# First feed-forward expansion: sixteen of its 22 weight blocks as seven quarter products

## The chip, the core and the metric

The kernel runs on one core of a Trainium2 chip. The metric is the device time of one launch in microseconds (us). Engines are named as in the profile: PE is TensorE, with PEld for its weight loads, DVE is VectorE, ACT is ScalarE, POOL is GpSimd, SP is SyncE, which here only issues transfers.

## What is computed

A hybrid layer (neighbourhood attention beside a state-space scan, then a feed-forward part with a convolution in its gate) and behind it a second layer with windowed attention and a plain gated feed-forward part. 512 tokens, model width 1024, hidden width 2816, all in float32. The change touches the first feed-forward part:

```python
def conv_glu(h, w_up, conv_w, conv_b, w_down):
    gate, val = jnp.split(h @ w_up, 2, axis=-1)
    gate = depthwise_conv(gate, conv_w, conv_b)
    return (jax.nn.silu(gate) * val) @ w_down

x = x + g1 * (jnp.concatenate([attn, y_ssd], axis=-1) @ w_out)
x = x + g2 * conv_glu(modulate(rms_norm(x, norm2_w), sh2, sc2), ffn_w_up, ffn_conv_w, ffn_conv_b, ffn_w_down)
```

The convolution has three taps along the tokens. The second layer is conditioned by `mod = silu(c) @ ada_w + ada_b` with 1024 x 6144 weights, needed from that layer's first normalisation on. This product does not need the first layer's result, so its work can stand anywhere before.

## The kernel before

Tokens lie along the free axis (512), features along partitions, in chunks of 128. All large weights come as 92 blocks of 128 x 2048 float32 (1 MB): 16 to 37 are the first expansion (`B_UP` = 16), 38 to 48 its output product (`B_DOWN`), 59 to 80 the second expansion (`B_UP2`), 81 to 91 its output. Two raw buffers alternate between even and odd blocks, and so do the split ones.

Every matrix product is made from two rounded parts per operand: high times high, high times low, low times high. So each block passes a chain of engines: SP loads it into `w_raw` (`load_block`, L274), ACT copies the rounded high part to `w_hi` (`high`, L281), POOL subtracts to get `w_lo` in four pieces of 512 (`low`, L290), and PE multiplies (`chunk_products`, L297). ACT may write `w_hi` of block b when PE has finished block b - 2. SP may load block b when the low part of block b - 2 is done. Block 17 has split buffers of its own in the arena ("aside").

A plain block of an expansion holds one gate tile and one value tile of 128 features over all 1024 inputs: 2 x 8 x 3 = 48 matmuls of 512 columns. For a block of the first expansion ("unit" u, block 16 + u) ACT then takes the centre tap with its bias from the gate's bank (L2082), DVE adds the two outer taps (L2435, L2437), ACT applies silu (L2085), and DVE multiplies with the value's bank into `HID` (L2621). Banks alternate between even and odd units.

The conditioning of the second layer is computed by DVE beside the first expansion: its weights are 24 rows of 1 MB in a ring of two (`load_ada`, L267), and `add_ada2` (L2426, two instructions of 128 x 1024, and a small sum, L2431) takes one. Row j may be loaded when row j - 2 is used. Twenty rows stand one after each unit, four beside the output stage.

Each engine has its own instruction list, written out by hand, and works it off in order; a wait holds up everything behind it on that engine. That holds for SP too: a transfer whose wait is not met keeps every later one from being issued.

Twenty of the 22 blocks of the second expansion are multiplied in another way (`Stage`, `seven`). The block is taken as 2 x 2 quarters (two output tiles by two halves of the inputs), the activations as 2 x 2 quarters (two halves of the inputs by two halves of the tokens), and seven products of quarters replace eight, each 4 x 3 matmuls of 256 columns (L1629). Weight sums come from DVE (L2297 and three more lines), high parts from ACT (L1858), low parts from POOL (L1339; products 0, 2, 5, 6) and DVE (L2311; 1, 3, 4). Sums of the activations are made once ahead, by DVE, with their high parts from ACT (L1940) and low parts from DVE (L2382) and POOL. The products are put together by DVE (left gate L2317, third sum L2323, right gate L2328, left value L2332) and POOL (L1348, L1350) with two copies by ACT (L1873); then silu on ACT (L1887) and gate times value on DVE (L2343). The sixth product waits for the third sum, the seventh for the left gate. At the end of the stage the first output block is split in quarters between ACT (L1911) and DVE (L2396).

Of the kernel before, what the change touches and what calls it, by code (L numbers as in the profile page):

```python
# [38 lines left out]
SEVENS, FIRSTS = 20, (B_UP2 + 2,)  # L39
QUARTERED = tuple(b + SEVENS + k for b in FIRSTS for k in range(2))  # L40


def sevens_before(b):
    return sum(min(max(b - first, 0), SEVENS) for first in FIRSTS)
# [52 lines left out]
A_ASIDE = {17: 0, 50: 0, 57: 0, 58: 4096, 90: 8192, 91: 12288}  # L97
# [21 lines left out]
def build(nc, T):  # L119

    es = ExitStack()
    with es:
# [91 lines left out]
        low_chunks_read = sem("low_chunks_read")  # L214
# [111 lines left out]
        def down_products(pe, b, off, gslot, bank_free=None):  # L326
# [16 lines left out]
            for k in range(2):  # L343
                for f in range(4, DC):
                    product(k, f)
            pe.wait_ge(tile_free, bank_free)
            for k in range(2):
                for f in range(4):
                    last = product(k, f)
                last.then_inc(half_used, 1)  # L350
# [108 lines left out]
        def normalise(dve, link, m, src, xn, hb, bank, gain, shift, aside=None, slots=2):  # L459
# [17 lines left out]
        t_sum, t_high, t_low, w_sum, seven_low, seven_snap, seven_sum, seven_more, a21_copied = map(sem, (  # L477
            "t_sum", "t_high", "t_low", "w_sum", "seven_low", "seven_snap", "seven_sum", "seven_more", "a21_copied"))
# [3 lines left out]
        XN2, HB2 = A(A_T, 2, 512), A(A_T + 1024, 2, 512)  # L482
        XRT, XN, turn_sum = A(A_XRT, 4, D), A(A_XN, 4, D), A(A_TURN, 2, D)
# [6 lines left out]
        F_OUT, F_UP, F_QKV, F_UP2 = 24, 32, 76, 88  # L490

# [8 lines left out]
        class Stage:  # L500


            def __init__(self, first, f, order, conv, full, sums, buffers):
                self.first, self.f, self.order, self.conv = first, f, order, conv
                self.used, self.high, self.low = used_after(first - 1), high_after(first - 1), low_after(first - 1)
                self.dve = order * (1 + 3 * SEVENS)
# [15 lines left out]
        up2 = Stage(B_UP2 + 2, 88, 0, False, 11264, 7168, ada[:, :])  # L522
# [709 lines left out]
        def _(sp):  # L1232
# [43 lines left out]
            sp.dma_start(XR, T["x"].rearrange("p (c n) -> p c n", c=DC)).then_inc(x_again, 16)  # L1276
            for u in range(2):
                load_block(sp, B_UP + u)
                load_ada(sp, T["ada2"][u], 24 + u)
            load_block(sp, B_UP + 2)  # L1280
            with sp.Fori(1, 11) as i:
                for u in range(2):
                    load_block(sp, B_UP + 1 + u, 2 * i)
                    load_ada(sp, T["ada2"][bass.ds(u + 2 * i, 1)].rearrange("a p n -> p (a n)"), 24 + u, 2 * i)
# [27 lines left out]
            def load_sevens(b):  # L1312

                for k in range(4):
                    load_block(sp, b + k)
                with sp.Fori(0, 9) as i:
                    for u in range(2):
                        load_block(sp, b + 4 + u, 2 * i, rate=8 * i)

            load_sevens(B_UP2)  # L1320
            load_block(sp, B_DOWN2)
            load_block(sp, B_DOWN2 + 1)
            with sp.Fori(0, 4) as i:
                for u in range(2):
                    load_block(sp, B_DOWN2 + 2 + u, 2 * i)
# [10 lines left out]
        def _(pool):  # L1336
# [8 lines left out]
            def more_sums(st, n, i=0):  # L1345
                pool.wait_ge(seven_snap, 40 * st.order + 2 * n + 2 + 4 * i)
                pool.wait_ge(seven_sum, 80 * st.order + 4 * n + 1 + 8 * i)
                nc.gpsimd.tensor_tensor(st.u4[n % 2], st.gate[n % 2][:, 256:512], st.p5_copy[n % 2], ALU.add).then_inc(seven_more, 1)  # L1348
                pool.wait_ge(seven_sum, 80 * st.order + 4 * n + 2 + 8 * i)
                nc.gpsimd.tensor_tensor(st.value[n % 2][:, 256:512], st.u3[n % 2], st.p5_copy[n % 2], ALU.add).then_inc(seven_more, 1)  # L1350

            def weighed(st, n, i=0):

                pool.wait_ge(tap_silu, 17 + 22 * st.order + n + 2 * i)
# [1544 lines left out]
```

## Time and profile before

| | |
|---|---|
| median of 3 runs | 1325.78 us (1325.70 to 1328.19) |
| the profiled execution's own time | 1324.79 us |
| its span, first to last instruction | 1323.0 us |
| busy: PE, DVE, ACT, POOL | 1273.6, 693.1, 626.9, 631.4 us |
| first expansion, one piece of the chain of waits from 398.50 | 242.08 us |

The span is read from the first to the last instruction; the own time has the launch around it. A share of busy time is a mean over stages, so the stage windows and the timelines of single engines matter here. Times in rows count from the start of the span.

### The profile page before, as it was taken

What the parts mean: (1) busy time and instruction counts of PE and PEld (TensorE: products, weight loads), DVE (VectorE), ACT (ScalarE), POOL (GpSimd) and SP (SyncE); (2) the same over time, 40 slices, a digit from 0 to 9 for tenths busy, and PEclk for the clock granted to TensorE, in tenths of its full rate; (3) what the DMA queues carried; (4) which work ended last, traced back from release to release, by engine and by line L of the source; (5) the groups of instructions that cost most, each with busy time, mean ns of one, the idle gap of its engine ahead of it and who ended that gap; (6) DMA issues with size and microseconds to landing.
All of it is one profiled execution on the core that took longest, in us unless ns stands there. A gap on an engine that the chain in (4) does not pass through costs nothing.

```text
span 1323.0 us, 20093 instructions
## 1 busy us (share of the span) xinstructions
PE 1273.6 (96%) x7184; PEld 1057.2 (80%) x7184; DVE 693.1 (52%) x1309; ACT 626.9 (47%) x1119; POOL 631.4 (48%) x533
## 2 busy tenths in 40 slices
PE   7999999899999999999999989999989999999998
PEld 1688888676777888888888878766869999997886
DVE  2576652668436444443532371587267787773113
ACT  3812555685435333333323454587366655662232
POOL 0235243268243444444665834354608666765561
PEclk9899999999999999999999989899999999999999
DMA  9417548041143555555322421110302223232221
GB/s 390 189 52 273 211 157 169 0 148 46 64 169 117 191 190 190 192 192 196 149 96 97 167 71 64 64 49 33 128 1 96 96 102 121 95 121 102 95 95 64
DMA packets 27405, 166.80 MB, mean 126 GB/s; under 512 B 2976, under 2 KB 5280, under 8 KB 8656
## 3 DMA queue, kind: packets, MB, share of 16 engines
q1 hardware_dynamic: 25328, 151.31, 32.6%
q10 hardware_dynamic: 2016, 14.68, 2.9%
q8 instruction: 38, 0.62, 0.2%
q14 instruction: 23, 0.19, 0.1%
HBM read 163.85 MB, written 6.32 MB: 129 GB/s over the span
## 4 chain that ended last, share of the span: by engine, by line
PE 84%; DVE 6%; ACT 3%; DMA 3%; POOL 2%; issue 2%; SPq 0%; DVEq 0%; ACTq 0%
PE bank L297 39%; PE bank L1629 14%; PE bank L356 12%; PE bank L333 6%; DMA ada_ring<-ada_dram 2%; PE bank L1486 1%; DVE ada_ring L2416 1%; PE bank L1458 1%; PE bank L580 1%; PE bank L594 1%; PE bank L566 1%; DMA w_raw<-w_dram 1%; DVE arena L2481 1%; PE bank L771 1%; PE bank L747 1%
## 5 line engine op out<-in xcount | busy, mean ns | idle before, releaser
L290 POOL TENSOR_TENSOR w_lo<-w_raw,w_hi 128x512 fp32r<-128x512 f32 x240 | 336.1, 1432 | 457.3 <-ACT w_hi L281 457.3
L297 PE MATMUL bank<-h_hi,w_hi 128*128 128x512 f32 x768 | 304.5, 396 | 5.8 <-DVE h_lo L472 4.3
L297 PE MATMUL bank<-h_lo,w_hi 128*128 128x512 f32 x768 | 301.9, 393 | 0.0
L297 PE MATMUL bank<-h_hi,w_lo 128*128 128x512 f32 x768 | 301.5, 393 | 0.0
L281 ACT ACTIVATE w_hi<-w_raw 128x2048 fp32r<-128x2048 f32 x64 | 122.6, 1916 | 210.0 <-PE bank L297 91.0
L297 PEld LDWEIGHTS bank<-h_hi,w_hi 128*128 128x128 f32 x768 | 145.9, 190 | 37.2 <-issue 7.2
L297 PEld LDWEIGHTS bank<-h_hi,w_lo 128*128 128x128 f32 x768 | 145.9, 190 | 31.1
L297 PEld LDWEIGHTS bank<-h_lo,w_hi 128*128 128x128 f32 x768 | 146.0, 190 | 28.9
L1629 PE MATMUL bank<-arena_rounded,w_hi 128*128 128x256 f32 x640 | 112.9, 278 | 0.0
L1339 POOL TENSOR_TENSOR w_lo<-w_raw,w_hi 128x512 fp32r<-128x512 f32 x60 | 78.1, 1304 | 69.0 <-ACT w_hi L1858 67.5
L2609 DVE TENSOR_TENSOR h_lo<-arena,h_hi 128x1024 fp32r<-128x1024 f32 x22 | 32.3, 1480 | 128.8 <-ACT h_hi L2107 123.1
L1629 PEld LDWEIGHTS bank<-arena_rounded,w_hi 128*128 128x128 f32 x640 | 97.4, 189 | 0.0
L2435 DVE SCALAR_TENSOR_TENSOR arena<-bank,params,arena 128x511 f32<-128x511 f32 (+1 forms) x36 | 25.4, 704 | 131.6 <-ACT arena L2082 111.4
L1629 PE MATMUL bank<-arena_rounded,w_lo 128*128 128x256 f32 x320 | 88.5, 277 | 0.0
L356 PE MATMUL bank<-w_hi,h_hi 128*128 128x512 f32 x176 | 68.8, 391 | 2.7 <-DVE w_lo L2396 2.7
L356 PE MATMUL bank<-w_lo,h_hi 128*128 128x512 f32 x176 | 68.5, 389 | 0.0
L356 PE MATMUL bank<-w_hi,h_lo 128*128 128x512 f32 x176 | 68.5, 389 | 0.0
L1629 PE MATMUL bank<-h_hi,w_hi 128*128 128x256 f32 x240 | 67.6, 282 | 0.4 <-DVE ada_ring L2323 0.4
L1629 PE MATMUL bank<-h_hi,w_lo 128*128 128x256 f32 x240 | 67.6, 282 | 0.0
L1629 PE MATMUL bank<-h_lo,w_hi 128*128 128x256 f32 x240 | 67.2, 280 | 0.0
L2426 DVE CUSTOM_DVE_ANT_0 ada_ring<-ada_ring,arena 128x1024 f32<-128x1024 f32 x48 | 62.3, 1335 | 0.0
L1629 PEld LDWEIGHTS bank<-arena_rounded,w_lo 128*128 128x128 f32 x320 | 60.1, 188 | 0.0
(319 smaller groups left out, 2543.7 us busy)
## 6 DMA issues: line engine op xcount, KB each, us to landing
w_raw<-w_dram SPq DMA_DIRECT2D x92, 1024.0 KB, 4.8
ada_ring<-ada_dram SPq DMA_DIRECT2D x30, 1024.0 KB, 4.8
ada_ring<-ada_dram ACTq DMA_DIRECT2D x14, 1024.0 KB, 5.0
arena<-ada_dram SPq DMA_DIRECT2D x4, 1024.0 KB, 10.3
arena<-x_dram SPq DMA_DIRECT2D x2, 2048.0 KB, 11.7
bias_copies<-bias_rows SPq DMA_DIRECT2D x1, 4096.0 KB, 17.4
arena<-bias_copies SPq DMA_DIRECT2D x4, 768.0 KB, 5.8
ada_ring<-rpb_dram SPq DMA_DIRECT2D x16, 128.0 KB, 8.9
```

The costliest lines, as they stand in the source:

```text
L281: nc.scalar.activation(w_hi[b % 2][:], w_raw[b % 2][:], ACT.Copy).then_inc(hi_done, 1)
L290: last = nc.gpsimd.tensor_tensor(w_lo[b % 2][:, part], w_raw[b % 2][:, part], w_hi[b % 2][:, part], ALU.subtract)
L297: last = nc.tensor.matmul(bank[:, :], w[:, ft, k, :], x[:, k, :], start=k == first and m == 0, stop=k == final and m == 2)
L333: last = nc.tensor.matmul(ps[f][:, :], w[:, k, f, :], x[:, 2 * gslot + k, :], start=bank_free is not None and k == 0 and m == 0, stop=False)
L356: last = nc.tensor.matmul(ps[2 * t + h][:, :], x[:, slot + k, part], w[n][:, k, cols], start=start and m == 0, stop=stop and m == 2)
L566: last = nc.tensor.matmul(bank[:, 256 * part:256 * part + 256], q1[rows, j, t * 128:(t + 1) * 128], keys, start=True, stop=True)
L580: last = nc.tensor.transpose(ps[TURN1[u % 2]][:, part], prob1[u % 4][:, part], ident)
L1339: nc.gpsimd.tensor_tensor(st.part[1][p], st.source(n, p), st.part[0][p], ALU.subtract).then_inc(lo_done, 1)
L1629: last = nc.tensor.matmul(product_at[p], w[:, k], x[:, k], start=k == 0 and m == 0, stop=k == 3 and m == 2)
L2426: last = nc.vector.tensor_tensor_reduce(out=src, in0=src, in1=row2, scale=1.0, scalar=0.0, op0=ALU.mult, op1=ALU.add, accum_out=dots[:, 2 ...
L2435: link(nc.vector.scalar_tensor_tensor(out=buf[:, 1:n], in0=src[:, 0:n - 1], scalar=w[:, 0, m], in1=buf[:, 1:n], op0=ALU.mult, op1=ALU.add))
L2609: nc.vector.tensor_tensor(h_lo[:, slot:slot + 2, :], HID[:, chunk, :], h_hi[:, slot:slot + 2, :], ALU.subtract)\
```

## The change

The first expansion's first six blocks (16 to 21) stay plain; blocks 22 to 37 are multiplied by the seven quarter products. `Stage` becomes general in its number of blocks, and the branches for a convolution are used: the centre tap is taken by ACT from the assembled gate in SBUF, the outer taps by DVE from there, silu by ACT a turn later, and gate times value by POOL (`weighed`). Ten of the 24 conditioning rows go into the six plain units (one in units 0 and 5, two in the others), fourteen into the output stage, two after each hidden part. The last turn of a stage is put in another order, in both expansions. The output stage begins with its lower four banks instead of its upper four.

```diff
+PLAIN1, PLAIN2 = 6, 2
+SEVENS = {B_UP + PLAIN1: FC - PLAIN1, B_UP2 + PLAIN2: FC - PLAIN2}
...
+        up1 = Stage(B_UP + PLAIN1, F_UP + 2 * PLAIN1, 0, True, PLAIN1, 6144, 24576, A(24576, 4096))
...
@@ SyncE
             for u in range(2):
                 load_block(sp, B_UP + u)
-                load_ada(sp, T["ada2"][u], 24 + u)
-            load_block(sp, B_UP + 2)
-            with sp.Fori(1, 11) as i:
-                for u in range(2):
-                    load_block(sp, B_UP + 1 + u, 2 * i)
-                    load_ada(sp, ..., 24 + u, 2 * i)
+                load_rows((u,))
+            for u in range(PLAIN1 - 3):
+                load_block(sp, B_UP + 2 + u)
+                load_rows((2 * u + 2, 2 * u + 3))
+            load_block(sp, up1.first - 1)
+            load_rows((ROWS_UP - 2,))
+            load_sevens(up1, range(ROWS_UP - 1, ROWS_UP + 2))
+            load_block(sp, B_DOWN)
             load_block(sp, B_DOWN + 1)
-            for u in range(2):
-                load_block(sp, B_DOWN + 2 + u)
-            for u in range(2):
-                load_ada(sp, T["ada2"][22 + u], 46 + u)
-            with sp.Fori(0, 4) as i:
-                for u in range(2):
-                    load_block(sp, B_DOWN + 4 + u, 2 * i)
+            sp.wait_ge(seven_low, up1.dve + 3 * up1.n + 2)
+            load_block(sp, B_DOWN + 2)
+            load_block(sp, B_DOWN + 3)
+            for b in range(B_DOWN + 4, B_QKV + 1):
+                row = ROWS_UP + 2 + 2 * (b - B_DOWN - 4)
+                load_rows(range(row, min(row + 2, 24)))
+                load_block(sp, b)
...
@@ TensorE
-            tiles(B_UP + 2, F_UP + 4, 9)
-            last_turn(B_UP + 20, F_UP + 40)
+            tiles(B_UP + 2, F_UP + 4, (PLAIN1 - 2) // 2)
+            sevens(up1)
...
@@ ScalarE
-            glu(B_UP, F_UP, True, 1)
+            high(act, B_UP + 2)
+            for u in range(PLAIN1 - 2):
+                plain_center(u)
+                plain_silu1(u)
+                if u:
+                    high(act, B_UP + u + 2)
+                turned_highs(up1, {0: (0, 1), 1: (2, 3)}.get(u, ()))
+            plain_center(PLAIN1 - 2)
+            plain_silu1(PLAIN1 - 2)
+            copy_a21(up1, 0)
+            for p in range(4):
+                high_slot(up1, 0, p)
+            plain_center(PLAIN1 - 1)
+            high_slot(up1, 0, 4)
...
@@ VectorE, last turn of a stage
-                left_gate(st, 19)
...
                 quarter_low(0)
-                third_sum(st, 19)
+                quarter_low(1)
+                left_gate(st, st.n - 1)
+                third_sum(st, st.n - 1)
                 split(0)
-                quarter_low(1)
+                quarter_low(2).then_inc(seven_low, 1)
                 split(1)
-                quarter_low(2)
-                dve.wait_ge(lo_done, low_after(b - 1))
-                quarter_low(3).then_inc(lo_done, 1)
-                right_gate(st, 19)
+                right_gate(st, st.n - 1)
...
@@ VectorE, first expansion
+            turned_sums(up1)
             dve.wait_ge(row2_out, 2)
-            with dve.Fori(0, 10) as i:
-                link.loop(i, 2)
-                gated(0, i)
-                gated(1, i)
-                link.end(10)
...
+            for u in range(PLAIN1 - 1):
+                plain_taps(u)
+                for k in range(2 if u else 1):
+                    add_ada2(row)
+                    row += 1
+                plain_product(u)
+                if u == 0:
+                    first_turned_low(up1)
+            first_sums(up1, 0)
+            last_sums(up1, 0)
+            low_slot(up1, 0, 1)
+            low_slot(up1, 0, 3)
+            plain_taps(PLAIN1 - 1)
+            low_slot(up1, 0, 4)
+            add_ada2(row)
+            plain_product(PLAIN1 - 1)
+            for n in range(up1.n - 1):
+                dve_turn(up1, n)
...
```

`load_rows` calls `load_ada` for each row it is given. A turn of DVE, `dve_turn`, is unchanged: left value of the block before, four weight sums of the next one, `finish` of the block before (the outer taps here, the multiplication L2343 in the second expansion), left gate, a low part, third sum, two low parts, right gate. GpSimd's turn is low part 0, low part 2, `weighed` of the block before (first expansion only), two sums, low parts 5 and 6.

SP's queue from block 16 on, before: a block (`w_raw`) and one row (`ada_ring`) by turns, in a loop that begins with block 19.

```order
L274 DMA w_raw<-w_dram 128x2048 [waits lo_done]
L267 DMA ada_ring<-ada_dram 128x2048 [waits ada_used]
L274 DMA w_raw<-w_dram 128x2048 [waits lo_done]
L267 DMA ada_ring<-ada_dram 128x2048 [waits ada_used]
L274 DMA w_raw<-w_dram 128x2048 [waits lo_done]
L1281 UNCONDITIONAL_BRANCH
L1281 ISA
L274 ISA [waits lo_done]
L274 DMA w_raw<-w_dram 128x2048
L265 REGISTER_ALU
L267 ISA [waits ada_used]
L267 DMA ada_ring<-ada_dram 128x2048
```

The same place in the change, from block 16 to block 20:

```order
L274 DMA w_raw<-w_dram 128x2048 [waits lo_done]
L267 DMA ada_ring<-ada_dram 128x2048 [waits ada_used]
L274 DMA w_raw<-w_dram 128x2048 [waits lo_done]
L267 DMA ada_ring<-ada_dram 128x2048 [waits ada_used]
L274 DMA w_raw<-w_dram 128x2048 [waits lo_done]
L267 DMA ada_ring<-ada_dram 128x2048 [waits ada_used] x2
L274 DMA w_raw<-w_dram 128x2048 [waits lo_done]
L267 DMA ada_ring<-ada_dram 128x2048 [waits ada_used] x2
L274 DMA w_raw<-w_dram 128x2048 [waits lo_done]
```

Blocks 18 and 19 stood next to each other; now rows 2 and 3 stand between them, and two rows ahead of each of blocks 20 and 21.

ACT from the high part of block 18 on, in the change (`L2130` the centre tap, `L2136` silu, `L1949` high parts of the activations' sums):

```order
L281 ACTIVATE w_hi<-w_raw 128x2048 [waits half_used,raw_in0]
L2130 ACTIVATE arena<-bank,params 128x512 [waits half_used,tile_free]
L2136 ACT_TABLE_LOAD
L2136 ACTIVATE arena<-arena 128x512 [waits tile_free]
L1949 ACTIVATE arena_rounded<-arena 128x1024 [waits t_sum] x2
L2130 ACTIVATE arena<-bank,params 128x512 [waits half_used,tile_free]
L2136 ACTIVATE arena<-arena 128x512 [waits tile_free]
L281 ACTIVATE w_hi<-w_raw 128x2048 [waits half_used,raw_in1]
L1949 ACTIVATE arena_rounded<-arena 128x1024 [waits t_sum] x2
L2130 ACTIVATE arena<-bank,params 128x512 [waits half_used,tile_free]
```

Before, the order was the same without the two pairs of L1949. The centre tap of unit 2, the last row, stood behind the high part of block 19 there too.

DVE at the end of the second expansion, before (`L2396` a quarter of the first output block, `L2609` the low part of a hidden part):

```order
L2343 TENSOR_TENSOR arena<-ada_ring 128x512 [waits seven_more,seven_sum,tap_silu]
L2317 TENSOR_TENSOR ada_ring<-bank,ada_ring 128x512 [waits seven_snap,half_used]
L2396 TENSOR_TENSOR w_lo<-w_raw,w_hi 128x512 [waits hi_done]
L2323 TENSOR_TENSOR ada_ring<-bank,ada_ring 128x256 [waits seven_sum,half_used]
L2609 TENSOR_TENSOR h_lo<-arena,h_hi 128x1024 [waits g_hi]
L2396 TENSOR_TENSOR w_lo<-w_raw,w_hi 128x512 [waits hi_done]
L2609 TENSOR_TENSOR h_lo<-arena,h_hi 128x1024 [waits g_hi]
L2396 TENSOR_TENSOR w_lo<-w_raw,w_hi 128x512 [waits hi_done]
L2396 TENSOR_TENSOR w_lo<-w_raw,w_hi 128x512 [waits hi_done,lo_done]
L2328 TENSOR_TENSOR ada_ring<-bank,ada_ring 128x256 [waits seven_more,half_used]
```

and in the change:

```order
L2352 TENSOR_TENSOR arena<-ada_ring 128x512 [waits seven_more,seven_sum,tap_silu]
L2393 TENSOR_TENSOR w_lo<-w_raw,w_hi 128x512 [waits hi_done] x2
L2326 TENSOR_TENSOR ada_ring<-bank,ada_ring 128x512 [waits seven_snap,half_used]
L2332 TENSOR_TENSOR ada_ring<-bank,ada_ring 128x256 [waits seven_sum,half_used]
L2609 TENSOR_TENSOR h_lo<-arena,h_hi 128x1024 [waits g_hi]
L2393 TENSOR_TENSOR w_lo<-w_raw,w_hi 128x512 [waits hi_done]
L2609 TENSOR_TENSOR h_lo<-arena,h_hi 128x1024 [waits g_hi]
L2337 TENSOR_TENSOR ada_ring<-bank,ada_ring 128x256 [waits seven_more,half_used]
```

Two quarters stand ahead of the left gate now, the third between the two hidden parts, and the fourth is POOL's.

## Rows read from the trace of the kernel before

**Rows 1.** Chain of waits, the first expansion: start us, us, what.

```profile
398.50 242.08 PE bank L297 x1056
```

**Rows 2.** Windows: stretch, length, busy (count) of PE, PEld, DVE, ACT, POOL, clock, DMA, GB/s.

```profile
398.50:420.00 21.50, 21.50 (x84) 17.52 (x85) 13.30 (x19) 14.72 (x19) 5.82 (x4) 0.88 0.01 2
450.00:500.00 50.00, 50.00 (x222) 41.40 (x221) 23.13 (x40) 15.56 (x15) 22.01 (x18) 1.00 0.54 189
1050.00:1100.00 50.00, 50.00 (x433) 50.00 (x432) 39.23 (x63) 29.74 (x57) 34.15 (x32) 1.00 0.30 105
```


**Rows 3.** Timeline of ACT, first expansion: start us, us, instruction, [idle before <-releaser].

```profile
433.90 1.92 ACT L281 ACTIVATE w_hi<-w_raw 128x2048 fp32r<-128x2048 f32 x1 [1.99 <-PE bank L297]
439.49 0.78 ACT L2082 ACTIVATE arena<-bank,params 128x512 f32<-128x512 f32 x1 [3.67 <-PE bank L297]
```

**Rows 4.** Timeline of SP's queue, blocks 16 to 20 with their rows.

```profile
366.79 0.33 SPq L274 DMA_DIRECT2D w_raw<-w_dram  x1
367.16 0.43 SPq L267 DMA_DIRECT2D ada_ring<-ada_dram  x1
...
389.43 5.50 SPq L274 DMA_DIRECT2D w_raw<-w_dram  x2
420.26 0.34 SPq L267 DMA_DIRECT2D ada_ring<-ada_dram  x1
...
425.87 0.33 SPq L267 DMA_DIRECT2D ada_ring<-ada_dram  x1
```

**Rows 5.** DMA issues of 366 to 368 us: count, KB each, us to landing.

```profile
w_raw<-w_dram SPq DMA_DIRECT2D x1, 1024.0 KB, 4.7
ada_ring<-ada_dram SPq DMA_DIRECT2D x1, 1024.0 KB, 6.8
```

**Rows 6.** Timeline of DVE: row 0, the taps of unit 1, row 1.

```profile
416.40 1.43 DVE L2426 CUSTOM_DVE_ANT_0 ada_ring<-ada_ring,arena 128x1024 f32<-128x1024 f32 x1
...
421.75 0.74 DVE L2435 SCALAR_TENSOR_TENSOR arena<-bank,params,arena 128x511 f32<-128x511 f32 x1
...
423.31 1.21 DVE L2426 CUSTOM_DVE_ANT_0 ada_ring<-ada_ring,arena 128x1024 f32<-128x1024 f32 x1
```

**Rows 7.** Timeline of POOL: the low parts of blocks 18 and 19.

```profile
414.18 7.04 POOL L290 TENSOR_TENSOR w_lo<-w_raw,w_hi 128x512 fp32r<-128x512 f32 x4 [19.79 <-ACT w_hi L281]
426.02 5.04 POOL L290 TENSOR_TENSOR w_lo<-w_raw,w_hi 128x512 fp32r<-128x512 f32 x4 [4.81 <-ACT w_hi L281]
```

**Rows 8.** Timelines of ACT and DVE, start of the second expansion: parts of the sums.

```profile
990.15 3.89 ACT L1940 ACTIVATE arena_rounded<-arena 128x1024 fp32r<-128x1024 f32 x4
...
993.60 2.12 DVE L2382 TENSOR_TENSOR arena_rounded<-arena,arena_rounded 128x1024 fp32r<-128x1024 f32 x1
```

**Rows 9.** Timelines of POOL, DVE, PE and ACT, quartered blocks of the second expansion.

```profile
1050.38 1.30 POOL L1339 TENSOR_TENSOR w_lo<-w_raw,w_hi 128x512 fp32r<-128x512 f32 x1 [0.21 <-ACT w_hi L1858]
...
1050.98 1.25 DVE L2343 TENSOR_TENSOR arena<-ada_ring 128x512 f32 x1
...
1053.58 0.42 DVE L2323 TENSOR_TENSOR ada_ring<-bank,ada_ring 128x256 f32<-128x256 f32 x1
...
1185.18 0.69 DVE L2343 TENSOR_TENSOR arena<-ada_ring 128x512 f32<-128x512 f32 x1
...
1054.74 0.28 PE L1629 MATMUL bank<-h_hi,w_hi 128*128 128x256 f32 x1
...
1184.68 0.63 ACT L1858 ACTIVATE w_hi<-w_raw 128x512 fp32r<-128x512 f32 x1 [0.23 <-PE bank L1629]
```

**Rows 10.** Groups by line, 1015 to 1190 us: busy us, mean ns | idle before, releaser.

```profile
L1348 POOL TENSOR_TENSOR ada_ring<-ada_ring 128x256 f32<-128x256 f32 x18 | 13.3, 739 | 22.7 <-ACT ada_ring L1873 22.7
```

**Rows 11.** Timeline of PE, first matmul of the second output product.

```profile
1197.00 0.47 PE L356 MATMUL bank<-w_hi,h_hi 128*128 128x512 f32 x1 [2.66 <-DVE w_lo L2396]
```

**Rows 12.** Timelines of ACT and POOL, an output block with two rows beside it.

```profile
684.27 1.92 ACT L281 ACTIVATE w_hi<-w_raw 128x2048 fp32r<-128x2048 f32 x1 [8.02 <-PE bank L333]
...
686.35 7.98 POOL L290 TENSOR_TENSOR w_lo<-w_raw,w_hi 128x512 fp32r<-128x512 f32 x4 [4.86 <-ACT w_hi L281]
```

More of the change, by code:

```diff
@@ L35 @@
 B_QKV, B_O, B_UP2, B_DOWN2, B_END = 49, 55, 59, 81, 92
-SEVENS, FIRSTS = 20, (B_UP2 + 2,)
-QUARTERED = tuple(b + SEVENS + k for b in FIRSTS for k in range(2))
+PLAIN1, PLAIN2 = 6, 2
+SEVENS = {B_UP + PLAIN1: FC - PLAIN1, B_UP2 + PLAIN2: FC - PLAIN2}
+QUARTERED = tuple(b + n + k for b, n in SEVENS.items() for k in range(2))
 def sevens_before(b):
-    return sum(min(max(b - first, 0), SEVENS) for first in FIRSTS)
+    return sum(min(max(b - first, 0), n) for first, n in SEVENS.items())
 def used_after(b):
@@ L343, in down_products @@
             for k in range(2):
-                for f in range(4, DC):
+                for f in range(4):
                     product(k, f)
@@ L347, in down_products @@
             for k in range(2):
-                for f in range(4):
+                for f in range(4, DC):
                     last = product(k, f)
@@ L482, in build @@
         XN2, HB2 = A(A_T, 2, 512), A(A_T + 1024, 2, 512)
+        tap_buf = [HID[:, 20 + u, :] for u in range(2)]
         XRT, XN, turn_sum = A(A_XRT, 4, D), A(A_XN, 4, D), A(A_TURN, 2, D)
@@ L1311, in _ @@
             load_block(sp, 58)
[L1312 to L1320, printed above, removed]
+            for b in range(B_UP2, up2.first):
+                load_block(sp, b)
+            load_sevens(up2)
             load_block(sp, B_DOWN2)
             load_block(sp, B_DOWN2 + 1)
+            sp.wait_ge(seven_low, up2.dve + 3 * up2.n + 2)
             with sp.Fori(0, 4) as i:
@@ L1412, in _ @@
             low_aside(pool, B_UP + 1)
-            lows(B_UP + 2, 28)
+            for u, t in ((0, 2), (1, 0), (2, 3)):
+                low(pool, B_UP + 2 + u)
+                low_turned(up1, t)
+            for b in range(B_UP + 5, up1.first):
+                low(pool, b)
+            pool_sevens(up1)
+            lows(B_DOWN + 2, 6)
             def plain_sum(f):
@@ L1884, in gate_silu @@
                 else:
[L1885 removed]
+                    act.wait_ge(seven_sum, 4 * st.before + 4 * n + 3 + 8 * i)
                 buf = (st.conv_out if st.conv else st.gate)[n % 2]
@@ L1940, in turned_highs, with act_turns @@
                     nc.scalar.activation(t_parts[t][0], st.h_sums[:, t], ACT.Copy).then_inc(t_high, 1)
[L1942 to L1952 removed]
+            def act_turns(st):
                 copy_a21(st, 1)
@@ L2292, in first_sums @@
             def first_sums(st, n, i=0):
-                dve.wait_ge(a21_copied, 20 * st.order + n + 1 + 2 * i)
+                dve.wait_ge(a21_copied, st.before + n + 1 + 2 * i)
                 if n:
@@ new lines, in _ @@
+            hidden_low(4, slice(20, 22), 6)
+            two_rows()
+            for t in range(4):
+                hidden_low(5 + t, slice(4 + 2 * t, 6 + 2 * t), 2 * (t % 2))
+                two_rows()
+            hidden_low(9, slice(12, 14), 0)
+            two_rows()
+            hidden_low(10, slice(16, 18), 2)
+            hidden_low(11, slice(14, 16), 0)
+            two_rows()
+            dve.wait_ge(mod2_part, 24)
+            link(nc.vector.scalar_tensor_tensor(out=gain3, in0=mod2[:, 8:16], scalar=1.0, in1=par_("mixpre"), op0=ALU.add, op1=ALU.mult))
```

331 lines of the change are left out of this document (148 added, 183 removed).

## Prediction

> **What bounds the kernel now.** Read the chain of waits first: in the first expansion it is one piece, TensorE alone, 22 blocks of 48 matmuls in 242.08 us [rows 1]. Then the stage windows: a window inside that stage has 222 matmuls of 512 columns in 50 us, so a plain block takes 48 x 50 / 222 = 10.81 us; a window inside the second expansion, which already works in quarter products, has 433 matmuls of 256 columns in 50 us, so a quartered block takes 84 x 50 / 433 = 9.70 us [rows 2]. TensorE is busy all the time in both. What the reader is to see in the timelines is how much room the suppliers leave: ScalarE copies a block's high part (1.92 us) as soon as TensorE is done with the block two before, at 433.90 [rows 3], GpSimd then makes the low part (5.04 us in four pieces) [rows 7], and about 3.7 us of the 10.81 are left. The load must have landed by then.
>
> **The gain.** Sixteen blocks go from 10.81 to 9.70 us: -17.8 us, if nothing else becomes the bound.
>
> **The plain blocks that are left, and SyncE's queue.** A block must wait behind the rows of the conditioning matrix that stand ahead of it, and a row waits until VectorE has used the row two before. Before, block 19 went out with block 18 (two issues within 389.43 to 394.93) [rows 4]. Now rows 2 and 3 stand between them, so block 19 waits until row 1 is used. I follow it in the times of the trace of before; TensorE wants unit 3 (block 19) at 433.8.
> - Row 1. The taps of unit 1 began at 421.75 [rows 6]; the change puts a 128x1024 difference ahead of them, which took 2.12 us beside GpSimd [rows 8]: 423.9. Taps take 1.56 (421.75 to 423.31), a row 2.56 until SyncE may go on (423.31 to 425.87) [rows 4, 6]: 428.0.
> - Block 19 is issued 0.4 us behind row 3, at 428.4. Of such a pair the first landed after 4.7 us, the second after 6.8 [rows 4, 5]: 435.2. High part until 437.2, low part until 442.2. Unit 3 starts 8.5 us late and ends at 453.1.
> - ScalarE reaches the centre tap of unit 2 only behind that high part and two new 0.97 us copies [rows 8]: 439.2, and 0.78 for the tap [rows 3]. Taps until 441.5. Row 3 now runs while GpSimd works; row 0 did so before and took 3.86 (416.40 to 420.26) [rows 4, 6]: 445.4. Block 20: issue 445.8, landing 452.6, high 454.6, low with a row beside it 7.04 [rows 7]: 461.6. Another 8.5 us.
> - Unit 3's centre tap waits behind high part 20: 455.4; taps 457.0, row 5 460.9, block 21 issued 461.3, landed 468.1, high 470.1, low 477.1; unit 4 ended at 472.4. Another 4.7 us.
>
> Sum: **+21.7 us**. With transfers of 4.7 us, no difference ahead and no slower row the same chain gives +8.4; with every half row waiting out a GpSimd piece about +24.
>
> **The start of the quarters.** Unit 5 ends at 487.9. Its release lets ScalarE make the fifth high part (0.63 [rows 9]), and VectorE then has to do a low part, row 9, the product, four sums of block 23 and three more steps before the sixth product of the first quartered block may run: 0.63 + 0.69 + 2.85 to 4.15 + 0.69 + 2.8 + 1.8 gives 497.4 to 498.7, where TensorE is there at 487.9 + 5/7 x 9.70 = 494.8. **+3.5 us** (2.5 to 5).
>
> **The quarters with a convolution.** In the second expansion VectorE multiplies gate and value in one instruction of 1.25 us; it began at 1050.98, with GpSimd in a piece from 1050.38 to 1051.68, and took 0.69 where GpSimd was idle (1185.18) [rows 9]. In its place stand two taps, whose operands now lie in SBUF; the product goes to GpSimd, which has a gap of 22.7 / 18 = 1.26 us a turn for it [rows 10]. The tap in SBUF is not in the trace: bounds are 0.75 each (taps from a bank, [rows 6]) and 0.75 + 1.30 each, a whole GpSimd piece waited out. The nearest row is the multiplication at the very place, so I take 1.31 for the first and 0.75 + 0.15 for the second: 0.96 more than 1.25. Behind it is the third sum, done at 1054.00, for which TensorE's sixth product waits; that began at 1054.74 [rows 9]. So 0.96 less 0.74, and 0.1 for the semaphore: 0.3 us a block, **+4.8 us** for 16 (0 if the taps are not held up, as 0.4 fits in the slack). The Trainium skill (SBUF — State Buffer, "Who interferes with whom") says that a VectorE instruction with two SBUF inputs and a GpSimd instruction that reads SBUF lock each other out for a whole instruction. By that rule the first tap waits as I have it, and GpSimd's next piece waits for the second; without it the sum would be 4.8 us smaller. The 1.25 against 0.69 bear it out.
>
> **The rest.** The last turn is reordered for both expansions: VectorE does two weight differences earlier and gives one to GpSimd. In the second expansion TensorE stood still for 2.66 us there and was released by one of them (L2396) [rows 11]: **-2.5 us** (0 to -2.7). The first expansion's last turn had no wait and gets the longer chain: **+0.5** (0 to 1.5). Ten of 24 rows stay with the plain blocks, 14 go beside the output stage, two a block. There such a pair already stood beside one block: high part at 684.27, low part until 694.33, next block 10.81 later at 695.1 [rows 12], so 0.7 us are left: 0 (0 to 3). If that cover goes, every output block pays. The pairs stand ahead of blocks 42 to 47 in SyncE's queue too, but those are issued when block 39 or later is still to come, some two blocks (21 us) before their high part, where 6.8 are needed: 0. The turned sums ahead of unit 0 fall in time in which VectorE waits for the first block: 0. Clock: at the start of the first expansion, after short work with gaps, the granted clock was 0.88 in the window, and 84 matmuls took 21.5 us instead of 18.9 [rows 2]; behind the gap of 2.66 us the first matmul took 0.47 and no more was lost [rows 11]. The three waits may bring this back; only behind the last does nothing cover it: **+1** (0 to 2.6). The Trainium skill (TensorE: Matmul & The Clock Gate, "HAM oscillation") says that waits between tiles throttle the array again each time; by it this would be 2.6.
>
> **Sum.** 21.7 + 3.5 - 17.8 + 4.8 - 2.5 + 0.5 + 1 = +11.2 us on the profiled execution's 1324.79 us: **1336 us**. The median of the three runs shown is 1325.78, so the two differ by 1 us; 0.2% (2.7 us) is about what can be told from no change.
>
> **Rivals.**
> 1. *The short chain: faster.* Row and block land side by side, each after about 4.7 us, and no port is shared. For it: most single loads took 4.7 [rows 5]. Against: the pair did not, and the slow row 0 stands there. Waits 8.4, no tap cost: 8.4 + 2.5 - 17.8 - 2.5 = -9.4, **1315 us**. It decides once the three waits come to less than about 10 us. Chance 0.12.
> 2. *GpSimd becomes the bound of a turn: slower still.* Four low parts of 1.30 [rows 9], two sums of 0.74 [rows 10], the new product of 1.3 and two taps that shut it out for 0.75 each make 9.5 of 9.70 us, and it waits for others in between. At 10.81 a block the gain is gone: another 13 us, **1349 us**. For it: these rows; against: the gap of 1.26. Chance 0.12.
> 3. *The two cancel.* The taps fit in the slack and the waits come to some 16 us (rows not slowed): 16 + 3 - 17.8 - 2.5 + 1 = 0, **1325 us**. Chance 0.10.
> 4. The forecast, 1329 to 1343 us: 0.66. That blocks 19 to 21 are not held up at all would need another order of SyncE's queue than the built program has.
>
> **Numbers.** 1336 us. The range leaves out the short chain and the upper part of rival 2: 1324 to 1348 us. Faster 0.12, same 0.10, slower 0.78.
>
> **What would show it.** Right: TensorE idle for some 8, 8 and 5 us ahead of units 3, 4 and 5, released by GpSimd's low part, whose own release goes back to a landing, with SyncE's issues of blocks 19 to 21 directly behind rows 3, 5 and 7; about 3 us idle in the first quartered block; about 10.0 us a quartered block with the wait ahead of the sixth product; no wait of 2.66 us at the end of the second expansion. Wrong: the plain blocks back to back, or a quartered block at 9.70 or at 10.8 us.

## The result

| | median | runs | ratio to the kernel before |
|---|---|---|---|
| before | 1326.7 us | 6 | |
| changed | 1338.7 us (1336.5 to 1340.0) | 6 | 1.0095 (95%: 1.0081 to 1.0109) |

The change makes the kernel slower by 12 us, against a forecast of 1336 us. The profiled execution of the changed kernel took 1338.87 us with a span of 1337.1 us, 14.1 us over the span before. TensorE's waits in the timeline of the changed kernel (in brackets the idle time and what ended it) show where it comes from:

```profile
443.39 0.79 PE L297 MATMUL bank<-h_hi,w_hi 128*128 128x512 f32 x1 [8.68 <-POOL w_lo L290]
463.96 0.79 PE L297 MATMUL bank<-h_hi,w_hi 128*128 128x512 f32 x1 [6.91 <-POOL w_lo L290]
479.13 0.50 PE L297 MATMUL bank<-h_hi,w_hi 128*128 128x512 f32 x1 [1.54 <-POOL w_lo L290]
501.31 0.55 PE L1639 MATMUL bank<-h_hi,w_hi 128*128 128x256 f32 x1 [3.99 <-DVE arena L2332]
661.79 0.50 PE L333 MATMUL bank<-h_hi,w_hi 128*128 128x512 f32 x1 [2.08 <-POOL arena L1372]
744.44 0.50 PE L297 MATMUL bank<-h_hi,w_hi 128*128 128x512 f32 x1 [0.73 <-POOL w_lo L290]
```

Where the chain of waits was one piece of TensorE before [rows 1], there are now six waits: ahead of units 3, 4 and 5, ahead of the sixth product of the first quartered block, at the end of the first expansion (half of the first output block has run by then, the other half waits for the last hidden part), and ahead of output block 46. The chain of waits of the changed kernel says where the second one comes from:

```profile
442.45 1.98 DVE ada_ring L2426
444.42 0.01 DVE small L2426
444.43 3.31 DVE ada_ring L2426
447.74 0.02 DVE small L2426
447.76 0.02 issue
447.78 0.33 SPq L267
448.10 0.06 issue
448.16 6.84 DMA w_raw<-w_dram
455.00 0.02 issue
455.02 0.02 ACT w_hi L281
```

Read it downwards: VectorE uses row 3 (two instructions of L2426), that lets SyncE issue row 5 (L267), behind it block 20 goes out, takes 6.84 us, and only then can ScalarE and GpSimd split it. Block 19 hangs on row 1 (issue at 429.54) and block 21 on row 5 (463.20) in the same way. The windows give the pace (columns as in [rows 2]):

```profile
443.39:457.05 13.66, 13.66 (x48) 10.72 (x48) 7.57 (x11) 2.03 (x2) 3.30 (x2) 0.81 0.58 230
463.96:477.60 13.64, 13.62 (x48) 10.70 (x48) 9.70 (x11) 3.93 (x4) 8.88 (x5) 0.81 0.77 302
479.13:490.00 10.87, 10.87 (x48) 8.97 (x49) 9.66 (x14) 2.27 (x4) 3.55 (x2) 1.00 0.71 283
501.31:520.00 18.69, 18.69 (x139) 18.69 (x140) 12.73 (x22) 10.65 (x20) 12.87 (x13) 0.86 0.22 80
560.00:580.00 20.00, 20.00 (x173) 20.00 (x173) 16.52 (x28) 13.25 (x25) 15.78 (x14) 1.00 0.30 108
```

Units 3 and 4 took 13.65 us for the 48 matmuls that take 10.87 us in unit 5: the granted clock was 0.81 behind the long waits. That is a mean of two levels: in unit 3 the first matmuls start 0.43 us apart (1.2 GHz), from 448.93 on 0.23 us apart (2.4 GHz). It was 0.86 where the quarters begin. There the sixth product of the first quartered block starts at 501.31 and that of the second at 513.62, 12.3 us later, where the following ones come 9.8 us apart: 2.5 us lost. The quartered blocks themselves are busy throughout.

How long one takes is best read from one instruction of VectorE from block to block (the left value, L2341):

```profile
565.74 0.42 DVE L2341 TENSOR_TENSOR arena<-bank,arena 128x256 f32<-128x256 f32 x1 [0.94 <-PE bank L1639]
575.54 0.42 DVE L2341 TENSOR_TENSOR arena<-bank,arena 128x256 f32<-128x256 f32 x1 [0.92 <-PE bank L1639]
585.37 0.42 DVE L2341 TENSOR_TENSOR arena<-bank,arena 128x256 f32<-128x256 f32 x1 [0.94 <-PE bank L1639]
```

9.80 and 9.83 us in turn, 9.815 on average. The same instruction of the second expansion comes every 9.76 us, in both kernels. So the convolution costs 0.055 us a block.

### The profile page after: what moved, and what is told of

Its sections match the earlier page's. It is cut to its first block, busy times and chain, and to the rows that moved or that the text cites. A ratio compares the mean times of both kernels' runs of the same rounds, so it can differ in the third digit from the quotient of the medians.

```text
span 1337.1 us, 21787 instructions
## 1 busy us (share of the span) xinstructions
PE 1267.0 (95%) x7760; PEld 1076.2 (80%) x7760; DVE 822.6 (62%) x1476; ACT 681.8 (51%) x1273; POOL 696.4 (52%) x582
## 4 chain that ended last, share of the span: by engine, by line
PE 80%; DVE 7%; ACT 4%; DMA 3%; POOL 3%; issue 2%; SPq 0%; DVEq 0%; ACTq 0%
PE bank L1639 25%; PE bank L297 23%; PE bank L356 12%; PE bank L333 5%; PE bank L1512 3%; DMA w_raw<-w_dram 3%; DVE ada_ring L2426 1%; PE bank L1484 1%; PE bank L584 1%; PE bank L598 1%; POOL w_lo L290 1%; PE bank L570 1%; PE bank L775 1%; ACT arena L823 1%; DVE bank L888 1%
## 5 line engine op out<-in xcount | busy, mean ns | idle before, releaser
L297 PE MATMUL bank<-h_hi,w_hi 128*128 128x512 f32 x512 | 208.3, 407 | 25.6 <-POOL w_lo L290 17.9
L297 PE MATMUL bank<-h_lo,w_hi 128*128 128x512 f32 x512 | 205.2, 401 | 0.0
L297 PE MATMUL bank<-h_hi,w_lo 128*128 128x512 f32 x512 | 205.0, 400 | 0.0
L1639 PE MATMUL bank<-arena_rounded,w_hi 128*128 128x256 f32 x1152 | 204.3, 279 | 0.0
L1639 PEld LDWEIGHTS bank<-arena_rounded,w_hi 128*128 128x128 f32 x1152 | 175.9, 189 | 0.0
L1639 PE MATMUL bank<-arena_rounded,w_lo 128*128 128x256 f32 x576 | 159.9, 278 | 0.0
L1639 PE MATMUL bank<-h_hi,w_hi 128*128 128x256 f32 x432 | 123.0, 285 | 4.4 <-DVE arena L2332 4.0
L2320 DVE TENSOR_TENSOR w_lo<-bank,w_hi 128x512 fp32r<-128x512 f32 x108 | 73.9, 686 | 30.4 <-ACT w_hi L1867 29.3
L1867 ACT ACTIVATE w_hi<-bank 128x512 fp32r<-128x512 f32 x108 | 64.2, 594 | 47.3 <-PE bank L1639 27.3
L2609 DVE TENSOR_TENSOR h_lo<-arena,h_hi 128x1024 fp32r<-128x1024 f32 x22 | 32.7, 1492 | 87.7 <-ACT h_hi L2076 87.7
L1867 ACT ACTIVATE w_hi<-w_raw 128x512 fp32r<-128x512 f32 x108 | 67.5, 625 | 32.7 <-PE bank L1639 27.1
```

Source lines behind the costliest of these rows:

```text
L297: last = nc.tensor.matmul(bank[:, :], w[:, ft, k, :], x[:, k, :], start=k == first and m == 0, stop=k == final and m == 2)
L1639: last = nc.tensor.matmul(product_at[p], w[:, k], x[:, k], start=k == 0 and m == 0, stop=k == 3 and m == 2)
L1867: nc.scalar.activation(st.part[0][p], st.source(n, p), ACT.Copy).then_inc(hi_done, 1)
L2320: nc.vector.tensor_tensor(st.part[1][p], st.source(n, p), st.part[0][p], ALU.subtract).then_inc(seven_low, 1)
L2609: nc.vector.tensor_tensor(h_lo[:, slot:slot + 2, :], HID[:, chunk, :], h_hi[:, slot:slot + 2, :], ALU.subtract)\
```

## Experiments

Ratios are to runs of the kernel before on the same chip, with a 95% interval. PE's first matmul of unit 0 moves between 396.0 and 401.6 us from run to run for reasons outside the change. So "stage" below is the time from that matmul to the norm behind the output stage (PE L417): 364.39 us before, 380.50 us in the changed kernel.

### The order of SyncE's queue

```diff
-            for u in range(PLAIN1 - 3):
-                load_block(sp, B_UP + 2 + u)
-                load_rows((2 * u + 2, 2 * u + 3))
-            load_block(sp, up1.first - 1)
-            load_rows((ROWS_UP - 2,))
-            load_sevens(up1, range(ROWS_UP - 1, ROWS_UP + 2))
+            load_block(sp, B_UP + 2)
+            load_block(sp, B_UP + 3)
+            load_rows((2,))
+            for u in range(2):
+                load_block(sp, B_UP + 4 + u)
+                load_rows((2 * u + 3, 2 * u + 4))
+            load_block(sp, up1.first)
+            load_rows((7, 8))
+            load_block(sp, up1.first + 1)
+            load_rows(range(9, 12))
...
```

> The changed kernel with another order of SyncE's queue alone: block 19 directly behind block 18, and each of blocks 20 to 23 ahead of the row that has to wait longest. Theory (the three waits come from the blocks' place behind the rows): no wait ahead of units 3, 4 and 5, and with it no slow clock in units 3 and 4. The waits were 8.68, 6.91 and 1.54 us and the slow units some 2.8 us each, 22.7 us in all; so about 1316 us, a ratio to the kernel before of 0.992. The wait of 3.99 us at the start of the quarters stays. Rival (VectorE with two rows a unit is the bound, and the order of the queue only shows it): the waits move to the taps and the rows, less than 8 us come back, 1331 us or more.

Measured: 1320.04 us, ratio 0.9959 (0.9944 to 0.9973); stage 363.20 us. The same instructions in the same units, with another order of SyncE's transfers, are 18.7 us faster, and the kernel is now faster than the one before. PE's waits of this run:

```profile
432.94 0.50 PE L297 MATMUL bank<-h_hi,w_hi 128*128 128x512 f32 x1 [1.68 <-POOL w_lo L290]
444.30 0.50 PE L297 MATMUL bank<-h_hi,w_hi 128*128 128x512 f32 x1 [0.18 <-POOL w_lo L290]
455.70 0.50 PE L297 MATMUL bank<-h_hi,w_hi 128*128 128x512 f32 x1 [0.20 <-POOL w_lo L290]
473.16 0.48 PE L1646 MATMUL bank<-arena_rounded,w_hi 128*128 128x256 f32 x2 [0.66 <-ACT arena L1889]
480.62 0.55 PE L1646 MATMUL bank<-h_hi,w_hi 128*128 128x256 f32 x1 [5.84 <-DVE arena L2339]
```

The waits ahead of units 4 and 5 are all but gone. The theory expected 1316 us; 1.7 us are left ahead of unit 3, and the start of the quarters waits 6.5 us instead of 4.0. So part of the rival is true: VectorE with two rows a unit was late too, only less late than the loads.

### Row 9, and both edits together

```diff
             low_slot(up1, 0, 4)
-            add_ada2(row)
             plain_product(PLAIN1 - 1)
...
-            rows_left = list(range(ROWS_UP, 24))
+            rows_left = list(range(ROWS_UP - 1, 24))
...
             hidden_low(11, slice(14, 16), 0)
             two_rows()
+            two_rows()
```

> The changed kernel with row 9 used beside the output stage instead of in unit 5; its load goes with it. Theory (the 3.99 us ahead of the sixth product of the first quartered block are row 9 in VectorE's order, 4.5 us with its sum, and the slow clock behind that wait is 2.7 us more): the wait and the slow stretch go, 6.7 us, so about 1332 us, ratio 1.004. Rival (the four sums of block 23 wait for its load, so the wait stays): within 1 us of 1338.7. The row costs the output stage up to 1 us more in both.

Measured: 1336.45 us, ratio 1.0078 (1.0064 to 1.0093). In the first expansion the theory holds: the wait at the start of the quarters is 0.30 us, the clock there 1.00, and the second half of the first output block begins 256.11 us behind unit 0 instead of 262.40. But the whole stage is only 2.2 us shorter. The output stage gave 4.1 us back. Some 1.6 us of them are a slow clock behind the wait at the end of the first expansion (2.06 us here, then 0.93 from 655.43 to 680; in the changed kernel 2.08 us, then 1.00). The others come from row 23. It had been put behind block 48 in SyncE's queue, was issued at 740.04, and VectorE stood idle for it (timeline of DVE). The high part of block 48 stands behind the work that this delayed, and TensorE waited ahead of that block (timeline of PE):

```profile
746.91 1.23 DVE L2429 CUSTOM_DVE_ANT_0 ada_ring<-ada_ring,arena 128x1024 f32<-128x1024 f32 x1 [8.49 <-DMA ada_ring<-ada_dram]
...
763.94 0.50 PE L297 MATMUL bank<-h_hi,w_hi 128*128 128x512 f32 x1 [2.15 <-POOL w_lo L290]
```

> Both edits together: SyncE's other order, and row 9 beside the output stage. Theory: the two add up, 22.7 + 6.7 = 29.4 us off 1338.7, about 1309 us, ratio 0.987; TensorE has no wait over 0.5 us from the start of unit 0 to the last quartered block. Rival (without the waits the weight pieces of block 22 come too late, as the waits had given them time): a new wait of 3 to 6 us at the start of the quarters, 1313 to 1316 us.

Measured: 1318.99 us, ratio 0.9948 (0.9934 to 0.9962); neither the theory's 1309 nor, for its reason, the rival's 1313 to 1316. The first expansion is 7.1 us shorter than with the order alone (238.00 against 245.12 us to the second half of the first output block). 2.15 us of the wait at the start of the quarters remain, and the late row gives 4.1 us back: here the wait ahead of block 48 is 2.21 us, with a slow clock behind it (0.86, some 1.6 us).

### The taps

```diff
+                buf, src = st.conv_out[n % 2], st.gate[n % 2]
+                link(nc.vector.scalar_tensor_tensor(out=buf[:, 0:S - 1], in0=src[:, 1:S], scalar=fconv[:, 2, m], in1=buf[:, 0:S - 1],
+                                                    op0=ALU.mult, op1=ALU.add))
                 outer_taps(buf, src, fconv, m, S, seven_taps)
```

> The changed kernel with one outer tap done twice in each quartered block of the first expansion, so that its output has that tap at double weight. Theory (the two taps of 1.95 us in place of the 1.25 us of the product used up the 0.74 us that the third sum had ahead of the sixth product, and no more; VectorE's chain to the third sum now sets the block): a block goes from 9.81 to 9.81 plus one tap of 0.67 to 0.75 us, about 10.5 us, and the kernel to about 1350 us. Rival (there is slack left, and the 0.05 us come from elsewhere): a block at 9.81 to 9.9 us, 1339 to 1340 us.

Measured: 1364.8 us; a block takes 11.51 us. The rival is out: VectorE's chain to the third sum sets the block. But the size is off, 1.70 us for one more tap instead of 0.7. The timelines of one turn say why, of DVE:

```profile
579.16 1.26 DVE L2347 SCALAR_TENSOR_TENSOR arena<-arena,params 128x511 f32<-128x511 f32 x1
580.45 0.75 DVE L2439 SCALAR_TENSOR_TENSOR arena<-arena,params 128x511 f32<-128x511 f32 x1
581.24 1.66 DVE L2441 SCALAR_TENSOR_TENSOR arena<-arena,params 128x511 f32<-128x511 f32 x1
```

and of POOL in the same turn:

```profile
577.17 2.70 POOL L1354 TENSOR_TENSOR w_lo<-w_raw,w_hi 128x512 fp32r<-128x512 f32 x2 [0.45 <-ACT w_hi L1867]
581.02 1.33 POOL L1354 TENSOR_TENSOR w_lo<-w_raw,w_hi 128x512 fp32r<-128x512 f32 x1 [1.15 <-ACT w_hi L1867]
```

GpSimd has a gap from 579.87 to 581.02. The first tap begins inside GpSimd's piece and ends 0.55 us after it; the second falls into the gap and takes 0.75 us; the third begins inside the next piece and again ends 0.55 us after it, having taken 1.66 us. In the changed kernel (DVE, then POOL) the first tap begins inside a piece that ends at 569.51, the second in the gap before 570.67: one waits, one fits.

```profile
568.81 1.25 DVE L2435 SCALAR_TENSOR_TENSOR arena<-arena,params 128x511 f32<-128x511 f32 x1
570.10 0.75 DVE L2437 SCALAR_TENSOR_TENSOR arena<-arena,params 128x511 f32<-128x511 f32 x1
...
566.81 2.70 POOL L1354 TENSOR_TENSOR w_lo<-w_raw,w_hi 128x512 fp32r<-128x512 f32 x2 [0.46 <-ACT w_hi L1867]
570.67 1.34 POOL L1354 TENSOR_TENSOR w_lo<-w_raw,w_hi 128x512 fp32r<-128x512 f32 x1 [1.16 <-ACT w_hi L1867]
```

The counterpart leaves one of the two taps out:

```diff
-                outer_taps(st.conv_out[n % 2], st.gate[n % 2], fconv, slice(n + st.plain, n + st.plain + 1), S, seven_taps)
+                nc.vector.scalar_tensor_tensor(out=buf[:, 0:S - 1], in0=src[:, 1:S], scalar=fconv[:, 2, m], in1=buf[:, 0:S - 1],
+                                               op0=ALU.mult, op1=ALU.add).then_inc(seven_taps, 1)
```

> The changed kernel with one of the two outer taps left out in each quartered block of the first expansion (its output lacks that tap). Theory (the taps use up the slack of the sixth product and 0.055 us more): with 0.67 us less ahead of the third sum the slack is back, a block goes from 9.815 to 9.76 us, the time that a block of the second expansion takes, and the kernel is 0.9 us shorter, about 1337.8 us. Rival (the 0.055 us a block have nothing to do with the taps): a block stays at 9.81 to 9.83 us.

Measured: the left value of two blocks in a row, timeline of DVE:

```profile
518.00 0.42 DVE L2341 TENSOR_TENSOR arena<-bank,arena 128x256 f32<-128x256 f32 x1 [0.87 <-PE bank L1639]
527.76 0.42 DVE L2341 TENSOR_TENSOR arena<-bank,arena 128x256 f32<-128x256 f32 x1 [0.87 <-PE bank L1639]
```

9.76 us, as in the second expansion. The total, 1335.66 us in a single run, is lower than the 0.9 us explain; the wait at the end of the first expansion fell from 2.08 to 0.71 us as well, since the last taps stand in it.

### The last turn alone

The kernel before, with the new order of the last turn in the second expansion (VectorE's part shown; GpSimd takes the fourth quarter):

```diff
-                left_gate(st, 19)
...
                 quarter_low(0)
+                quarter_low(1)
+                left_gate(st, 19)
                 third_sum(st, 19)
                 split(0)
-                quarter_low(1)
+                quarter_low(2).then_inc(seven_low, 1)
                 split(1)
-                quarter_low(2)
...
```

> The kernel before with the new order of the last turn alone, in the second expansion: VectorE's two weight differences ahead of the left gate, the third behind the first hidden part, the fourth on GpSimd. Theory (the wait of 2.66 us for one of these differences is what the change took away there): the wait is gone, about 1323.8 us, ratio 0.998. Rival (GpSimd's added difference or the later left gate takes it back in the output stage): within 1 us of the kernel before.

Measured: 1324.62 us, ratio 0.9984 (0.9975 to 0.9993), 1.8 us by the medians. The wait of [rows 11] is gone from the trace. The interval holds the expected 0.998.

### Towards a faster version

Row 23 ahead of block 48 in SyncE's queue:

```diff
-                load_block(sp, b)
                 if row == 23:
                     load_rows((23,))
+                load_block(sp, b)
```

> Both edits as before (blocks ahead of rows, row 9 beside the output stage), but with row 23 ahead of block 48 in SyncE's queue instead of behind it. In the run with both edits VectorE waited for row 23 before the next stage. Theory (the 7 us won in the first expansion were given back there, some 4 us of them): about 1315 us, ratio 0.992. Rival (an eighth stop for rows beside the output stage costs that by itself): 1318 to 1319 us.

Measured: 1317.72 us, ratio 0.9931 (0.9918 to 0.9944); stage 361.47 us, against 360.19 with row 23 behind the block. The profiled execution took 1322.58 us, the longest of the five. The theory's part came true: VectorE no longer waits for row 23, nor TensorE ahead of block 48, which gives the 4.1 us back. In their place stand three losses. The first expansion is 1.2 us longer (its waits at the start of the quarters are 0.67 and 2.43 us, instead of 2.15). Three rows in a row stretch GpSimd's low part of block 46 to 8.09 us (a wait of 1.77 instead of 0.73 us). And the clock fell behind two waits, one of 2.07 us at the end of the first expansion and this one. The windows behind them:

```profile
639.10:658.00 18.90, 18.90 (x76) 15.48 (x77) 16.86 (x21) 5.51 (x5) 11.46 (x6) 0.91 0.48 172
724.40:735.00 10.60, 10.60 (x40) 8.61 (x41) 8.91 (x13) 2.71 (x5) 6.92 (x6) 0.84 0.57 199
```

At full clock 90 matmuls take 20.43 us (the window in the last section), so the 116 here took 29.5 instead of 26.3 us: 3.2 us. The three make 5.4 us and account for the loss in this execution; the rival, that an eighth stop costs something by itself, holds for the 1 us of the longer low part.

The next version makes the high part of the next block ahead of the silu, and the turned sum's low part after unit 4:

```diff
                 plain_center(u)
-                plain_silu1(u)
                 if u:
                     high(act, B_UP + u + 2)
+                plain_silu1(u)
...
-                if u == 0:
-                    first_turned_low(up1)
+            first_turned_low(up1)
```

> The same as with row 23 early, and two moves within the plain units: ScalarE makes the high part of the next block ahead of the silu instead of behind it, and VectorE's low part of a turned sum goes from unit 0 to behind unit 4. Theory (the 1.67 us ahead of unit 3 are GpSimd's low part that waits for a high part queued behind the silu, and VectorE then reaches the weight pieces of block 22 earlier): no wait ahead of unit 3, less than 1 us at the start of the quarters, about 1311.5 us, ratio 0.989. Rival (VectorE with its two rows a unit beside GpSimd's low parts is the bound of the units): the time moves to another wait, 1314 to 1315 us.

Measured: 1316.51 us, ratio 0.9919 (0.9905 to 0.9933); stage 358.11 us. No wait is left ahead of units 3 to 5, as the theory has it, but 2.43 us remain at the start of the quarters, as the rival has it: VectorE works from unit 3 to 470.6 us without a pause and comes late to block 22. Behind that wait the clock was 0.83 in this execution, where it was 1.00 behind an equal wait of 2.43 us in the run with row 23 early.

Two more small moves (`copy_a21` is the copy of the fourth quarter):

```diff
             high_slot(up1, 0, 4)
+            copy_a21(up1, 1)
             plain_silu1(PLAIN1 - 1)
...
             hidden_low(10, slice(16, 18), 2)
+            two_rows()
             hidden_low(11, slice(14, 16), 0)
             two_rows()
-            two_rows()
```

> The run with the high part ahead of the silu, and three more small moves: the fourth quarter of block 23 is copied by ScalarE ahead of the silu of unit 5 instead of behind the weight pieces of block 22; and rows 21 and 22 stand between the last two hidden parts of the output stage instead of next to row 23. Theory (VectorE stood still for 0.84 us for that copy on the way to the sixth product, and GpSimd's low part of the last output block took 8.09 us because three rows ran beside it): the wait at the start of the quarters goes from 2.43 to about 1.6 us, the one ahead of the last output block from 1.77 to about 0.7 us; 1314.5 us, ratio 0.990. Rival (the waits only move to the next instruction): 1316 to 1317 us.

Two moves are meant, and the output block is 46, the one whose low part took 8.09 us. Measured: 1315.68 us, ratio 0.9923 (0.991 to 0.9937); stage 356.35 us. The wait in the output stage fell to 0.66 us as expected. At the start of the quarters 2.05 us remain, and the next block waits 1.58 us: the rival's case. The clock behind the 2.05 us was 1.00, so part of the shorter stage is the slow clock that the previous version's profiled execution had there.

And the last product, from GpSimd's list to the end of VectorE's last turn (its waits left out here):

```diff
-                    if q == 2 and st.conv:
-                        weighed(st, st.n - 1)
...
                 finish(st, st.n - 1)
+                    nc.vector.tensor_tensor(HID[:, n + st.plain, :], st.conv_out[n % 2], st.value[n % 2], ALU.mult).then_inc(tile_free, 2)
```

> The same, and the last product of gate and value in the first expansion on VectorE instead of GpSimd. Theory (the wait of 2.07 us at the end of the first expansion ends with this product, 1.27 us on GpSimd; VectorE took 0.69 us for the same operation): the wait goes to about 1.5 us, another 0.6 us less, and with a wait that short the granted clock may stay at 1.0 behind it: 1314 us, ratio 0.990. Rival (the first expansion's end is set by the taps, the silu and the right gate before it, and VectorE's product finds GpSimd in a weight piece and waits for it): the wait stays at 2 us, no difference.

Measured: 1314.39 us, ratio 0.991 (0.9892 to 0.9928), the fastest version; stage 355.96 us. The wait at the end went from 2.05 to 1.70 us, less than expected. The step from the run before is within the uncertainty; against the kernel before and the changed one the version is clearly faster.

## Why the prediction came out, and where it missed

The terms of the sum, as predicted and as the two traces have them:

| term | predicted | measured |
|---|---|---|
| sixteen blocks in quarters | -17.8 | -18.0 (10.885 to 9.76 us each) |
| blocks 19 to 21 behind the rows | +21.7 | +22.7 (17.1 waits, 5.6 slow clock) |
| start of the quarters | +3.5 | +4.0 |
| taps in SBUF | +4.8 | +0.9 |
| end of the first expansion | +0.5 | +2.1 |
| clock | +1 | +2.5 |
| output stage | 0 | +0.7 |
| end of the second expansion | -2.5 | -2.7 |

The measured column sums to 12.2; of the 1.9 us that are left to 14.1, 0.9 lie before unit 0 (399.39 against 398.50), and 1.0 were not traced.

- **The gain** came in whole. The windows made both durations about 0.07 us too short, because matmuls that straddle an edge count in full: 242.08 us less 2.6 for the slow start, over 22, is 10.885 us, and the period of the second expansion is 9.76 us. The errors cancelled in the difference.
- **SyncE's queue** decided, as forecast, and the chain holds link by link: block 19 was issued at 429.54 (forecast 428.4) and landed at 436.39 (435.2); block 20 at 448.16 (445.8) and 455.00 (452.6); block 21 at 463.20 (461.3) and 470.04 (468.1). A transfer behind rows took 6.84 us each time, the upper of the two durations weighed. The other order of the queue, 18.7 us faster, shows the cause.
- **The slow clock in units 3 and 4** cost little on top: the next block's landing, not the matmuls, ended each unit's wait, so a unit 2.8 us longer met a wait that much shorter. Forecast were waits of 8.5, 8.5 and 4.7 us; 8.68, then 6.91 + 2.8, then 1.54 + 2.8 were found.
- **The taps** are the step that failed. The prediction took 1.31 and 0.90 us, 0.96 more than the multiplication, and 0.3 us a block. They took 1.25 and 0.75 (568.81 to 570.76, 1.95 in all), 0.70 more than the multiplication. By the prediction's own slack of 0.74 [rows 9] and its 0.1 for the semaphore that leaves 0.06 us a block, and 0.055 was found. That the slack was gone was right, as the doubled tap shows; that the second tap would meet GpSimd was wrong, since GpSimd then waits for a high part of ScalarE (1.16 us). The Trainium skill (SBUF — State Buffer, "Who interferes with whom") has a VectorE instruction with two SBUF inputs contend with a GpSimd instruction that reads SBUF, for a port pair that one of them holds exclusively. The taps that began inside a GpSimd piece agree, 1.25 and 1.66 us against 0.75. One reading beside this was wrong: at 1185.18, where the multiplication took 0.69, GpSimd was not idle. A piece of it ran until 1185.31, and the next one, from 1185.39, took 1.63 instead of 1.30 us, so there it seems to be GpSimd that was held up.
- **The clock term** was mis-sized, 2.5 for 1, and in another place than named: not behind the last of the three waits (1.54 us, clock 1.00) but behind the wait at the start of the quarters. It was just inside the bound of 2.6.
- **The end of the first expansion** was mis-sized, 2.1 for 0.5, above its bound of 1.5. The right gate, the last centre tap, taps, silu and product follow one another there, and GpSimd's product alone takes 1.26 us beside weight pieces. Without one tap the wait is 0.71 us.
- **The output stage**, put at 0 (0 to 3), cost 0.7: GpSimd's low part of block 46, with two rows beside it, took 7.05 us, and TensorE waited for it.
- **The rivals.** The short chain fell with the transfers of 6.84 us; GpSimd as the bound of a turn fell with 9.815 us a block; the two did not cancel.

So the forecast of 1336 us stands near the measured 1338.7 with the help of an error: the taps were 3.9 us too dear, and three small terms 3.8 us too cheap together (1.6 at the end, 1.5 of clock, 0.7 in the output stage). That these nearly cancel is luck.

## What to carry to other kernels

When work with its own loads is packed into fewer steps, follow the shared issue queue first: a load whose wait is not met holds every later one, and ordering transfers by when their wait is met was worth more (18.7 us) than the arithmetic saved (18 us). Price an instruction inserted in a full chain by what the other engines do at that very moment, not by its duration. And follow moved work to where it ends up: with row 9 out of the units, 4.1 of the 6 to 7 us won there were lost again in the output stage, by a wait for row 23 and by slow clock.

## What the hardware showed that was not expected

- Equal waits of TensorE did not have equal results for the clock. Behind a wait of 2.05 us at the end of the first expansion the clock stayed at 1.00 in the run with both edits; behind 2.07 us at the same place it was 0.91 with row 23 early (window above), and behind 2.06 us it was 0.93 with row 9 out. This is the window of the run with both edits:

```profile
637.57:658.00 20.43, 20.43 (x90) 16.91 (x91) 19.17 (x23) 7.75 (x6) 13.33 (x7) 1.00 0.59 210
```

The Trainium skill (TensorE: Matmul & The Clock Gate, "HAM oscillation") describes a kernel whose waits for data let the array be throttled again at every tile. The traces agree for 8.68, 6.91, 5.84 and 3.99 us. Behind 1.54 us here and 2.66 us before, the clock stayed at 1.00; behind 1.77 us with row 23 early it was 0.84, and behind 2.43 us both outcomes occurred. What decides there stays open.

- A tiny VectorE instruction can wait as long for GpSimd as a large one. The sum of two columns behind a row (timeline of DVE, changed kernel) took 1.13 us, begun inside one of GpSimd's low parts (414.94 to 421.97), and 0.16 us where GpSimd was idle:

```profile
420.86 1.13 DVE L2431 TENSOR_TENSOR small<-small,params 128x2 f32<-128x2 f32 x1
429.18 0.16 DVE L2431 TENSOR_TENSOR small<-small,params 128x2 f32<-128x2 f32 x1
```
